# Hybrid decoder step on eight cores: order of the sample updates, the z projection and the gate scaling in the mLSTM heads

## The edit

TensorE's order in a chunk becomes o, scores, z, sample update, transposes of the previous chunk's output, sample numerator, prompt numerator, state update. The list of bank uses follows (z ahead of the sample update). VectorE updates the sample state in the order 0, 2, 3, 1. ScalarE copies z ahead of the transposed output, and scales the gates (now the function `gate_norm`) behind the keys of the next chunk, or at the end of the chunk for the last one. The write-back of the sample state waits for the update that is now last.

```diff
             pj(("v", h, c), "A", ("v", h))
             tp(("k", h, c))
-            if c > 1:
-                tp(("y", h, c - 1))
             if c == 15:
                 pj(("k", h, 16), "A", ("k", h))
             pj(("o", h, c), "A", ("o", h))
+            pj(("z", h, c), "A", ("z", h))
             pj(("su", h, c), "D")
-            pj(("z", h, c), "A", ("z", h))
+            if c > 1:
+                tp(("y", h, c - 1))
...
@@ tensor_program, head_chunk
             scores(h, c)
+            tokens("z", h, c)
+            sample_update(h, c)
             if c > 1:
                 y_transpose(h, c - 1)
-            sample_update(h, c)
-            tokens("z", h, c)
+            sample_num(h, c)
             mlstm(h, c)
-            sample_num(h, c)
             chunk_update(h, c, 0)
...
@@ scalar_program, head_chunk
             if c > 1:
+                gate_norm(h, c - 1)
                 cast(h, c, 0)
                 cast(h, c, 1)
...
             copy_out(("o", h, c), to[:, :], func=AF.Tanh, scale=0.5)
+            copy_out(("z", h, c), zs[:, :], func=AF.Silu)
             if c > 1:
                 y_out_T(h, c - 1)
-            copy_out(("z", h, c), zs[:, :], func=AF.Silu)
             if c % 4 == 2 and c < 14:
                 mask_v(h, c // 4 + 1)
+            if c == 16:
+                gate_norm(h, 16)
+
+        def gate_norm(h, c):
             e.wait_ge(pool_G, CH(h, c))
             e.wait_ge(pool_rstd, CH(h, c))
             if c > 1:
...
@@ vector_program, sample_state
-            for r in range(4):
+            for r in (0, 2, 3, 1):
...
@@ sync_program, state_out
-            e.wait_ge(dve_cu, cus_pos(h, c, 3) + 1)
+            e.wait_ge(dve_pj, pj_read(("su", h, c)))
```

More of the change, by code:

```diff
@@ L866, in first_banks @@
             if dc == 0:
-                e.wait_ge(act_pj, pj_free[P3_FIRST - 1][1])
+                e.wait_ge(act_pj, pj_read(("z", NH - 1, 16)))
                 e.wait_ge(dve_pj, pj_read(("su", NH - 1, 16)))
```

## What the kernel has to compute

```python
def mlstm_chunk(carry, inp):
    C, n, m = carry                      # matrix memory 512x512 per head
    q, k, v, ig, lf = inp
    ...
    s = jnp.einsum('bhtd,bhsd->bhts', q, k) * w_intra
    num = jnp.einsum('bhts,bhsv->bhtv', s, v) + w_inter[..., None] * jnp.einsum('bhtd,bhdv->bhtv', q, C)
    den = jnp.sum(s, axis=-1) + w_inter * jnp.einsum('bhtd,bhd->bht', q, n)
    h = num / jnp.maximum(jnp.abs(den), jnp.exp(-m_t))[..., None]
    ...
    C_new = decay[..., None, None] * C + jnp.einsum('bhsd,bhsv->bhdv', kw, v)
    n_new = decay[..., None] * n + jnp.sum(kw, axis=2)
    return (C_new, n_new, m_new), h
...
    h = ((h - mu) * lax.rsqrt(var + EPS)).reshape(B, T, MLSTM_WIDTH) * mh_norm_g.astype(f32)
    y_mlstm = jax.nn.sigmoid(o) * h.astype(x.dtype) * jax.nn.silu(z_m)
```

## Baseline

| what | us |
|---|---|
| time, median of 3 runs (lowest to highest) | 1486.78 (1486.42 to 1487.52) |
| the profiled execution: its own time | 1489.27 |
| its span on the slowest core (all cores: 1478.4 to 1487.7) | 1487.7 |
| TensorE busy | 1380.8 (93%) |
| VectorE busy | 809.4 (54%) |
| ScalarE busy | 666.2 (45%) |
| GpSimd busy | 411.0 (28%) |
| granted TensorE clock, mean, slowest core | 0.987 |

### Its profile

How to read it: one execution, slowest core, us unless ns; L and a number is a source line. 1 busy time by engine, 2 the same in 40 slices (tenths; PEclk the granted TensorE clock), 3 DMA queues, 4 the chain that set the end, 5 groups by cost and what they waited for, 6 DMA issues and landing times.

```text
span 1487.7 us, 27808 instructions; the slowest of 8 cores (1478.4 to 1487.7 us)
## 1 busy us (share of the span) xinstructions
PE 1380.8 (93%) x8392; PEld 653.7 (44%) x8392; DVE 809.4 (54%) x1472; ACT 666.2 (45%) x1285; POOL 411.0 (28%) x390
## 2 busy tenths in 40 slices
PE   4689899999999999999999999999998999999996
PEld 2344454444444444444444444444443445444452
DVE  2342632668675668675668675667674222224425
ACT  3445423565655555655555655555653111112212
POOL 3121001434343434343434343434342000000001
PEclk9899999999999999999999999999999999999998
DMA  9697007456767688766689767689669725826406
GB/s 178 152 189 127 19 19 158 144 155 201 181 188 185 154 205 227 180 189 183 153 204 232 178 189 182 154 209 233 175 192 247 172 89 136 183 85 202 164 21 207
DMA packets 135995, 246.90 MB, mean 166 GB/s; under 512 B 9099, under 2 KB 48907, under 8 KB 135834
## 3 DMA queue, kind: packets, MB, share of 16 engines
q1 hardware_dynamic: 95758, 205.70, 45.3%
q0 software_dynamic: 40096, 39.41, 19.0%
HBM read 191.11 MB, written 94.11 MB: 192 GB/s over the span
## 4 chain that ended last, share of the span: by engine, by line
PE 79%; issue 5%; DMA 5%; ACT 5%; DVE 4%; POOL 1%; SPq 1%; ACTq 0%; DVEq 0%; POOLq 0%
PE PJ L573 29%; PE PJ L589 8%; PE CU L638 4%; PE NUM L705 4%; PE PJ L910 3%; PE CU L910 3%; PE PJ L860 2%; ACT to L994 2%; PE NUM L860 2%; PE CU L860 2%; PE SN L910 2%; PE CU L812 1%; PE TP L670 1%; DMA ring<-w_in 1%; PE PJ L812 1%
## 5 line engine op out<-in xcount | busy, mean ns | idle before, releaser
L573 PE MATMUL PJ<-ring,hnT 128*128 128x512 bf16 x2256 | 522.2, 379 | 37.1 <-ACT to L994 34.7
L573 PEld LDWEIGHTS PJ<-ring,hnT 128*128 128x128 bf16 x2256 | 214.1, 97 | 302.9 <-issue 64.9
L1327 DVE SCALAR_TENSOR_TENSOR Cst<-Cst,decb,CU 128x512 f32<-128x512 f32 x256 | 179.8, 744 | 113.6 <-PE CU L638 111.9
L1598 POOL TENSOR_SCALAR to<-to 128x512 f32<-128x512 f32 x64 | 95.5, 1492 | 307.5 <-ACT to L994 307.5
L1068 ACT ACTIVATE Cbf<-Cst,decb 128x512 bf16<-128x512 f32 x256 | 170.3, 714 | 7.6 <-DVE Cst L1325 5.1
L1110 ACT ACTIVATE GR<-zs,sm 128x512 f32<-128x512 f32 x64 | 46.2, 722 | 214.8 <-POOL sm L1605 214.8
L1581 POOL CAST Csb<-Css 128x2048 bf16<-128x2048 f32 x64 | 120.8, 1887 | 0.0
L589 PE MATMUL PJ<-hnT,ring 128*128 128x512 bf16 x512 | 115.2, 379 | 0.1
L1601 POOL TENSOR_TENSOR zs<-to,zs 128x512 f32<-128x512 f32 x64 | 81.3, 1270 | 84.7 <-ACT zs L994 84.7
L1340 DVE SCALAR_TENSOR_TENSOR Css<-Css,decb,CU 128x512 f32<-128x512 f32 x128 | 89.5, 741 | 0.0
L1572 POOL TENSOR_SCALAR rs<-ss 128x1 f32<-128x1 f32 (+1 forms) x34 | 6.6, 193 | 281.0 <-ACT sqy L1196 192.8
(11 more groups left out here) (305 smaller groups left out, 2151.0 us busy)
## 6 DMA issues: line engine op xcount, KB each, us to landing
Css<-sC SPq DMA_DIRECT2D x64, 1024.0 KB, 8.9
C_s<-Css SPq DMA_DIRECT2D x64, 1024.0 KB, 6.1
ring<-w_in POOLq DMA_DIRECT2D x28, 1024.0 KB, 14.5
yTs<-ysp SPq DMA_DIRECT2D x32, 512.0 KB, 6.9
xt<-xp SPq DMA_DIRECT2D x16, 512.0 KB, 8.0
ysp<-yTb SPq DMA_DIRECT2D x16, 512.0 KB, 5.2
ypS<-ypsp SPq DMA_DIRECT2D x32, 256.0 KB, 5.3
xr<-xp SPq DMA_DIRECT2D x16, 512.0 KB, 5.6
```

Source lines behind the costliest of these rows:

```text
L573: ins = e.matmul(out=b[:, :], lhsT=hnT[:, kc, c0:c1], rhs=w[:, kc, :], start=(kc == 0), stop=(kc == 7))
L1327: e.scalar_tensor_tensor(out=cst[:, dc, :], in0=cst[:, dc, :], scalar=decb[:, 4 * c + h:4 * c + h + 1], in1=CU[dc % 2][:, :], op0=ALU.mult ...
L1598: e.tensor_scalar(out=to[:, :], in0=to[:, :], scalar1=1.0, scalar2=None, op0=ALU.add).then_inc(*own.up())
```

## A guess before measuring

The prediction took TensorE to bound the four heads, mainly through z's wait for o's bank. It summed 1486.8 - 35 + 8 + 3 = 1463 and took 1462 us, 8 in 10 between 1452 and 1476.

## On the chip

The kernel now needs 1.2% less time.

| kernel | median us | ratio to before (95% interval) |
|---|---|---|
| before | 1486.97 | |
| changed | 1470.28 | 0.988 (0.9867 to 0.9893) |

The changed kernel is 16.7 us faster; 1462 us was forecast, between 1452 and 1476.

The account below looks back on a forecast made before the run.

Parts of the forecast that it names:

- The bank wait goes, -35 us: TensorE, line 573: z no longer waits for ScalarE to empty o's bank, about 0.55 us in each of 64 chunks; -35 us.
- The numerator waits about 0.1 us for NUM: TensorE, L702: VectorE frees NUM 1.23 us after the sample update starts, other work fills 1.2 us; perhaps 0.1 us lost.
- The order 0, 2, 3, 1 frees both CU banks in time: VectorE's sample updates: both CU banks free by about 2.6 us, when the chunk update wants them; 0 to 0.1 us lost.
- The 1.28 us VectorE operation shrinks: L1422, run side by side with the 1.27 us GpSimd product before, should shrink once they are apart; no size given.
- the strongest way to slower: L1422 keeps 1.28 us, gate scaling comes 1.1 us later, scores wait for kT in every chunk; about 1515 us.
- GR, the scaled gates, about 6 us behind z, the keys copied by then: ScalarE: gate scaling about 6 us behind z against 4.4 us before, with the next keys already copied.
- The scores wait up to 0.1 us for kT, the transposed keys: TensorE's scores: casts and kT come up to 0.1 us late, a wait costing 1.4 us over 53 chunks before.
- About 1 us at each head's end, +3: Ends of the heads: the first query copy waits behind the statistics, about 1 us each; +3 us in all.
- +8 us: New waits in the chunks of the heads, together about 0.15 us x 64, entered in the sum as +8 us.
- -24: The heads: the terms -35, +8 and +3 us taken together.

## Looking back

### Why the prediction was right in its mechanism and 8 us too low

The kernel went from 1487.0 to 1470.3 us; forecast were 1462 us and a range of 1452 to 1476. The main cause of the measured gain is that the z projection no longer waits for the PSUM bank of the o projection (34.7 us of idle TensorE before, none after), and that the other moves keep most of what this would open again. The trace shows the first, and the runs show that the one does not pay without the other: with z moved ahead of the sample update alone the kernel took 1523.5 us, 36 more than before, and with the gate scaling moved alone 1482.0 us, 5.6 less than the kernel before beside it.

- **The bank wait goes, -35 us: right.** TensorE's idle time at the k, v, o and z projections fell from 37.1 to 4.4 us. It was less fixed than forecast: 0.6 us in 41 chunks, 0.5 us in six, 0.4 us in 13 and 0.2 us in the 15th chunk of each head. The steps around it gained as well, in waits too short for the profile's list of waits: the k transposes, which had come 0.12 us late behind the keys' copy in most chunks, came on time (6.4 us in sum).
- **The numerator waits about 0.1 us for NUM: right in kind, too small.** The step ahead of it grew from 0.23 to 0.40 us, 12.0 us over 64 chunks. The forecast let it start when VectorE's row ends, 1.23 us after the sample update; it started at 1.39 us, as 0.15 us lies between the end of that row and the matmul that it releases. With the sample numerators put back behind it, it started at the same 1.39 us and the kernel took 1484.4 us: VectorE sets that start, the sample numerators only fill the time ahead of it.
- **The order 0, 2, 3, 1 frees both CU banks in time: right.** The step behind grew by 0.03 us. With the order put back the kernel took 1496.0 us, 25.7 more.
- **The 1.28 us VectorE operation shrinks: right.** It runs in 0.21 us now, and the strongest way to slower, which hung on it, did not come about. (Its own price was off: 0.6 us over 53 chunks on top of 1486.8 is 1519 us, not 1515.)
- **GR, the scaled gates, about 6 us behind z, the keys copied by then: right.** GR starts 5.8 us after the end of z (4.4 before). With the gate scaling put back ahead of the keys the kernel took 1509.8 us, 39.5 more.
- **The scores wait up to 0.1 us for kT, the transposed keys: mis-sized.** The wait is 0.2 us in most chunks, and the step to the scores took 10.1 us more in sum. With v and kT copied ahead of two casts the wait vanished and the kernel took 1463.8 us, 6.4 us less; the o copy, next in ScalarE's queue, took back a third of it.
- **About 1 us at each head's end, +3: right in kind, too small.** The ends of the heads took 3.1 us more, but these stretches, too, hold a z projection each that lost its bank wait. By the forecast's own terms (-0.55 + 0.12 us in each of seven stretches, and +3) they would have come out even. Two waits for VectorE grew there: that for the read of the first queries (none before, 0.7 us in three heads), and that for an empty bank of the state update in the 16th chunks (0.2 us before, 0.8 us now).

So the "+8 us" for new waits (0.15 us times 64 is in fact 9.6) was in truth 22.1 (10.1 and 12.0), and the gain that stood against it was larger than 35 as well. Within the first 15 chunks of the heads the two errors, both from waits too short for that list, nearly cancel, and that part of the agreement is luck: -22.3 us measured, -24 by the terms. At the ends of the heads nothing cancelled the 3 us. In all the heads shortened by 19.2 us where -24 was forecast.

The other 2.5 us (19.2 in the heads, 16.7 in the time) are lost, as far as the profiled executions show, behind the heads, in a place that the prediction did not look at. From the last sample update to the merge stage it takes 19.1 us on the slowest core, 15.8 before. There TensorE waits for the first load of the merge stage's pool output, on seven of eight cores:

```profile
PE PJ L897 <- DMA ypS<-ypsp: 3.4, 1, 3.4
```

(the list of waits of the changed kernel's slowest core; 0.9 to 2.7 us on the others that have it). SyncE issues this load right behind a write-back of sample state, and it comes 9.6 us ahead of the head stage's last matmul on NUM, 10.7 us before. That is 1.1 us; more is in the transfer. The four parts of the load took 14.1 us from issue to landing (median) and 8.3 us before, and the write-back ahead of them 16.1 and 5.5 us. What changed beside them is a weight load of 1 MB that GpSimd issues. Issues in the changed kernel, and the time of the four parts to landing,

```profile
1090.34 0.99 POOL L1573 DMA_DIRECT2D ring<-wbm  x1
1091.96 4.34 SPq L1709 DMA_DIRECT2D ypS<-ypsp  x4
DMA to landing us min/median/max: 13.0/14.1/14.9
```

and in the kernel before:

```profile
1114.17 3.18 SPq L1704 DMA_DIRECT2D ypS<-ypsp  x4
1114.98 0.99 POOL L1568 DMA_DIRECT2D ring<-wbm  x1
DMA to landing us min/median/max: 6.1/8.3/10.1
```

The weight load now goes out 1.6 us ahead of the pool output, and went out 0.8 us behind it before. This order holds on all cores of all six kernels with z ahead of the sample update (the changed one among them), and these show the wait on six to eight cores; the kernel before and the one with only the gate scaling moved have the old order on all cores and no such wait. That the weight load delays the other is argued from this; no run held it back.

### What to carry to other kernels

When two PSUM banks alternate, the order of the allocations decides whose copy a matmul waits for; count two back in the list before and after a move. A swap of this kind may pay only together with the moves that fill or shorten the chains it exposes: here the swap alone cost 36 us, and put back one by one each of the three companions was worth 14 to 40 us, in contrast to the 5.6 us that one of them brought without the swap. A list of waits with a floor hides most of a 0.2 us wait that comes in every chunk: compare start-to-start steps of one chunk in both traces. And between the end of a row and the start of the matmul that it releases lay 0.15 us (VectorE) and 0.25 us (ScalarE) here; a chain that is added up from rows alone comes out that much short at each hand-over.

### What the runs showed of the hardware

A VectorE operation on 128 x 1 elements took 1.28 us when it started together with a 1.27 us GpSimd product of two 128 x 512 operands in SBUF, and 0.21 us when it did not. Over the 64 chunks of the changed kernel:

```profile
L1427 DVE SCALAR_TENSOR_TENSOR sm<-sm,wcol 128x1 f32<-128x1 f32 x64 | 13.7, 214 | 0.5 <-issue 0.5
```

The mean was 1146 ns before and 1155 ns with the gate scaling moved alone, and 214 or 215 ns in all six kernels with z ahead of the sample update, the changed one among them. The Trainium skill, SBUF — State Buffer, section "🔬 SBUF: two separate sides", states that a VectorE instruction with two SBUF inputs and a GpSimd one that reads SBUF exclude each other for the whole instruction. The trace agrees: both rows started at 568.30 us and ended within 0.01 us of each other. It is so also where they did not start together, as in this chunk of the kernel before:

```profile
293.05 1.26 POOL L1601 TENSOR_TENSOR zs<-to,zs 128x512 f32<-128x512 f32 x1 [1.32 <-ACT zs L994]
293.39 0.94 DVE L1422 SCALAR_TENSOR_TENSOR sm<-sm,wcol 128x1 f32<-128x1 f32 x1 [0.24 <-issue]
```

The operation started 0.34 us after the product and ended with it, at 294.33 against 294.31. In 57 of the 64 chunks before it took 0.92 to 1.32 us and ended 0.01 to 0.02 us behind the product, whenever it had started; in the other seven, where the product was over or nearly over, it took 0.21 us. No run moved only this pair apart, so its share of the gain isn't measured by itself.
